# A transformer layer on eight cores: the router's product with x turned round, its mixed weights made between attention steps, first gathers issued a stage earlier, stage ends without a GpSimd drain

**Profiler page.** One profiled execution on the slowest core, in us unless ns is written; L12 is line 12 of the kernel. 1 busy time (PEld: TensorE's weight loads), 2 busy tenths in 40 slices (PEclk: granted clock), 3 DMA queues, 4 the chain that ended last, 5 costly groups with the idle time before them and its releaser, 6 DMA issues. The chain is left out here.

```text
span 1471.4 us, 32096 instructions; the slowest of 8 cores (1432.2 to 1471.4 us)
## 1 busy us (share of the span) xinstructions
PE 1191.9 (81%) x11335; PEld 690.5 (47%) x11335; DVE 728.2 (49%) x1604; ACT 761.8 (52%) x1035; POOL 427.9 (29%) x468
## 2 busy tenths in 40 slices
PE   0899997999999969993999988987645999998500
PEld 0344443666666624442665545444422455666400
DVE  2476662556565661113415446678852333333288
ACT  2254445999999912222868888997201222222132
POOL 0244442111111101111002222443634355555210
PEclk9999998999999989996858898999866999999855
DMA  9566543566565537776446765755215578999697
GB/s 181 134 156 138 132 92 57 75 82 78 73 81 81 74 60 79 79 84 116 114 87 114 130 107 94 139 80 117 65 57 192 202 237 284 317 303 330 215 328 319
DMA packets 75535, 209.17 MB, mean 142 GB/s; under 512 B 12396, under 2 KB 19436, under 8 KB 67184
## 3 DMA queue, kind: packets, MB, share of 16 engines
q0 software_dynamic: 55936, 153.14, 51.3%
q1 hardware_dynamic: 19440, 53.91, 11.8%
HBM read 240.84 MB, written 84.41 MB: 221 GB/s over the span
## 5 line engine op out<-in xcount | busy, mean ns | idle before, releaser
L1262 ACT ACTIVATE s_PTf<-pair 128x1024 bf16<-128x1024 f32 (+1 forms) x288 | 273.4, 1001 | 65.7 <-PE pair L371 58.8
L352 ACT ACTIVATE s_PT<-pair 128x1024 bf16<-128x1024 f32 (+1 forms) x288 | 261.5, 1032 | 6.3 <-PE pair L371 5.8
L371 PE MATMUL pair<-s_QT,s_KT 64*128 64x256 bf16 (+1 forms) x2304 | 239.6, 286 | 26.7 <-ACT s_PTf L1262 9.6
L843 PE MATMUL bank<-s_V,s_PT 128*128 128x129 bf16 x2240 | 177.6, 222 | 5.8 <-DVE s_PT L362 5.7
L843 PEld LDWEIGHTS bank<-s_V,s_PT 128*128 128x128 bf16 x2240 | 128.2, 98 | 65.1 <-issue 64.5
L1514 PE MATMUL bank<-s_Vp,s_PTf 128*128 128x65 bf16 x2240 | 131.9, 207 | 16.1 <-DVE s_PTf L362 10.9
L1514 PEld LDWEIGHTS bank<-s_Vp,s_PTf 128*128 128x128 bf16 x2240 | 95.8, 105 | 87.2 <-issue 87.1
L371 PEld LDWEIGHTS pair<-s_QT,s_KT 64*128 64x128 bf16 x2304 | 76.3, 95 | 112.8 <-issue 76.7
L317 PE MATMUL bank<-s_Oflat,s_hT 128*128 128x512 bf16 x512 | 122.1, 383 | 0.0
L1305 DVE TENSOR_TENSOR s_Vp<-s_V,s_eb 128x1040 bf16<-128x1040 bf16 (+1 forms) x80 | 94.5, 1216 | 7.7 <-PEq L882 7.7
L1693 ACT ACTIVATE s_sg<-pair 128x288 f32<-128x288 f32 (+7 forms) x64 | 28.2, 444 | 124.3 <-PE pair L317 110.6
(11 more groups left out here) (289 smaller groups left out, 1944.8 us busy)
## 6 DMA issues: line engine op xcount, KB each, us to landing
s_Oflat<-xb SPq DMA_DIRECT2D x36, 512.0 KB, 5.4
wg_scratch<-wg POOLq DMA_DIRECT2D x64, 256.0 KB, 5.2
wu_scratch<-wu POOLq DMA_DIRECT2D x64, 256.0 KB, 5.2
wd_scratch<-wd POOLq DMA_DIRECT2D x64, 256.0 KB, 5.0
s_xT<-xT SPq DMA_DIRECT2D x16, 512.0 KB, 5.2
out<-s_xgT SPq DMA_DIRECT2D x16, 512.0 KB, 8.4
hm_scratch<-s_hmb SPq DMA_DIRECT2D x16, 256.0 KB, 2.3
s_wdb<-ys_scratch POOLq DMA_DIRECT2D x4, 1024.0 KB, 21.7
```

The lines of the kernel that those rows point to most:

```text
L352: e.activation(out=PT[:, g % RING, :].rearrange("p (z n) -> p z n", z=2)[:, :, 0:n], in_=pairs[g % 2][:, :].rearrange("p (z n) -> p z n", ...
L371: mm = e.matmul(out=banks[2 * (g % 2) + z][:, k * 256:(k + 1) * 256 - q0], lhsT=KT[64 * z:64 * z + 64, kb // 8, st["d"], (kb % 8) * 128:(k ...
L843: mm = e.matmul(out=banks[4 + 2 * (u % 2) + z][:, q * 129:(q + 1) * 129], lhsT=PT[:, g % RING, at0:at0 + 128], rhs=V[:, st["kb"] + k, st[" ...
L1262: e.activation(out=PT[:, g % RINGF, :].rearrange("p (z n) -> p z n", z=2)[:, :, 0:n], in_=pairs[g % 2][:, :].rearrange("p (z n) -> p z n", ...
```

**Starting point.**

| what | value |
|---|---|
| time, median of 3 runs | 1486.4 us (1476.93 to 1535.84) |
| profiled execution: its own time / its span | 1473.06 us / 1471.4 us |
| spans of the eight cores | 1432.2 to 1471.4 us |
| granted TensorE clock, mean of a core | 0.897 to 0.926 |
| TensorE matmul busy | 1191.9 us (81%) |
| TensorE weight load busy | 690.5 us (47%) |
| ScalarE busy | 761.8 us (52%) |
| VectorE busy | 728.2 us (49%) |
| GpSimd busy | 427.9 us (29%) |

**Computes.**

```python
h = rmsnorm(x);  proj = h @ w_in
o_d = differential attention (4 heads);  o_f = forgetting attention (8 heads)
x = x + concat(o_d, o_f) @ w_out
hm = rmsnorm(x)
g_logits = hm @ wg_r + bg_r            # 4 groups
e_logits = hm @ we_r + be_r            # 16 experts; top group, then top 2 in it
for e in range(16):
    y += combine[:, e] * (silu(hm @ w_gate[e]) * (hm @ w_up[e])) @ w_down[e]
out = rmsnorm(x + y)
```

**Modification.**

`x` jobs: x was the stationary operand (128x128 float32, loaded for every chunk) and the 20 router columns streamed. Now the 20 columns are stationary and 256 tokens stream, so 8 matmuls serve two tiles; the result is 20 x 256, is copied to SBUF, and two small matmuls (`back`) turn it round. The `x` jobs also get the urgency of their pair of tiles in place of the lowest. The mixed weights' jobs `m` are assumed to have their data 20 us after the block starts, so the scheduler no longer puts them first; the refill of `wo` waits for other steps. The first four token gathers move to the end of the fourth block. All five blocks end without the drain of GpSimd's queue. The temporary of the norm is halved, and the norm runs in two halves.

```diff
-        job("DVE", ("evac", u), 0.75, [("value", g)] + [("evac", u - 1)] * (u >= 1))
+        job("DVE", ("evac", u), 0.75, [("value", g)] + [("evac", u - 1)] * (u >= 1) + [("o", 2 * (5 - st["i"]) + 1)] * (st["i"] <= 5))
+    job("SP", ("wot", 0), 0.1, [])
     for k in range(8):
-        job("PE", ("m", k), 0.5, [("m", k - 1)] * (k >= 1), 0.0)
+        job("PE", ("m", k), 0.5, [("m", k - 1)] if k else [("wot", 0)], -10.0)
+    job("SP", ("wo", 0), 0.1, [("m", 7)])
...
-            job("PE", ("x", p, k), 0.47, ([("x", p, k - 1)] if k else [("xt", p), ("m", 7)] + [("x", p - 1, 3)] * (p >= 1)), 100.0 + p)
-        job("DVE", ("keep_x", p), 0.25, [("x", p, 3)])
+                job("PE", ("x", n, k), 0.48, [("x", n, k - 1)] * (k >= 1) + [("xt", n, k // 4)] * (k % 4 == 0) + [("back", n - 1)] * (n >= 1 and k == 0), 2 * n + 0.2)
+            job("DVE", ("keep_g", n), 0.45, [("x", n, 7)] + [("keep_x", n - 1)] * (n >= 1))
+            job("PE", ("back", n), 0.7, [("keep_g", n)], 2 * n + 0.1)
+            job("DVE", ("keep_x", n), 0.25, [("back", n)])
...
-                ready[n] = max(done[a] + (6.0 if a[0] in ("xt", "home") else ...
+                ready[n] = max(done[a] + (20.0 if a[0] in ("wot", "wo") else 6.0 if a[0] in ("xt", "home") else ...
...
-                    with nc.Block() as block:
+                    with nc.Block(no_gpsimd_drain=True) as block:     # all five blocks
...
-                                e.wait_ge(s["powered"], 18 + 4 * c)
+                                e.wait_ge(s["powered"], 22 + 2 * c)
                                 e.dma_start(out=wo[:, c, :], in_=w_out[:, c, :]).then_inc(wo_in, 16)
...
-                                e.tensor_scalar(out=hmf[:], in0=x2t[tk], scalar1=ssc[:, tk:tk + 1], scalar2=None, op0=ALU.mult).then_inc(hmf_ok, 1)
-                                e.tensor_tensor(out=hmb[:], in0=hmf[:], in1=gbf[:], op=ALU.mult).then_inc(hmb_ok, 1)
+                                for hf in range(2):
+                                    half = slice(512 * hf, 512 * hf + 512)
...
+                                    e.tensor_scalar(out=hmf[:], in0=x2t[tk][:, half], scalar1=ssc[:, tk:tk + 1], scalar2=None, op0=ALU.mult).then_inc(hmf_ok, 1)
...
                             weight_rows(e, wgb_d, 0, wg0, w0_in[0])
                             weight_rows(e, wub_d, 0, wu0, w0_in[1])
+                            e.wait_ge(hm_out, 16 * 16)
+                            e.wait_ge(index_ok, 2)
+                            for t in range(4):
+                                token_rows(e, t)
...
-                                for c in range(2 * k, 2 * k + 2):
-                                    mm = e.matmul(out=bank[:, 0:20], lhsT=xT[p % 2][:, c, :], rhs=grw[:, c, :], start=(c == 0), stop=(c == 7))
+                                mm = e.matmul(out=bank[0:20, 0:256], lhsT=grw[:, c, :], rhs=xT[c // 4][:, c % 4, :], start=(c == 0), stop=(c == 7))
...
+                                for q in range(2):
+                                    mm = e.matmul(out=bank[:, 256 + 20 * q:276 + 20 * q], lhsT=GT[n % 2][0:20, 128 * q:128 * q + 128], rhs=idf[0:20, :],
...
-                        for t in range(4):
-                            token_rows(e, t)
                         down_weights(0)
```

More of the change, by code:

```diff
@@ L114, in job @@
         engine[key], cost[key], urgent[key] = eng, us, urgency
-        needs[key] = [a for a in after if a in engine or a[0] in ("value", "evac", "place", "tell", "project", "norm", "logit", "exp", "score")]
+        needs[key] = [a for a in after if a in engine or a[0] in ("value", "evac", "place", "tell", "project", "norm", "logit", "exp", "score", "o")]
     first_of = {st["u"]: g for g, st in reversed(list(enumerate(steps)))}
@@ L137, in order_work @@
         home = [("score", 30 + 60 * (p // 2))] if p < 4 else [chunks[sum(len(weigh_chunks(i)) for _, i in units[:8 * (p // 4)]) - 1], ("score", last_of[8 * (p // 4) - 1])]
-        job("SP", ("xt", p), 0.5, [("x", p - 2, 3)] * (p >= 2))
         job("SP", ("home", p), 0.5, home)
-        for k in range(4):
-            job("PE", ("x", p, k), 0.47, ([("x", p, k - 1)] if k else [("xt", p), ("m", 7)] + [("x", p - 1, 3)] * (p >= 1)), 100.0 + p)
-        job("DVE", ("keep_x", p), 0.25, [("x", p, 3)])
+        if p % 2 == 0:
+            n = p // 2
+            for h in range(2):
+                job("SP", ("xt", n, h), 0.5, [("x", n - 1, 4 * h + 3)] * (n >= 1))
+            for k in range(8):
+                job("PE", ("x", n, k), 0.48, [("x", n, k - 1)] * (k >= 1) + [("xt", n, k // 4)] * (k % 4 == 0) + [("back", n - 1)] * (n >= 1 and k == 0), 2 * n + 0.2)
+            job("DVE", ("keep_g", n), 0.45, [("x", n, 7)] + [("keep_x", n - 1)] * (n >= 1))
+            job("PE", ("back", n), 0.7, [("keep_g", n)], 2 * n + 0.1)
+            job("DVE", ("keep_x", n), 0.25, [("back", n)])
         job("PE", ("o", p), 0.65, [("evac", a)] + [("o", p - 1)] * (p >= 1) + [("logit", p - 2)] * (p >= 2), p + 0.5)
@@ L154, in order_work @@
         job("DVE", ("take", p), 0.3, [("logit", p)] + [("log", p - 2)] * (p >= 2))
-        job("DVE", ("log", p), 0.5, [("take", p), ("root", p), ("keep_x", p)] + [("log", p - 1)] * (p >= 1))
+        job("DVE", ("log", p), 0.5, [("take", p), ("root", p), ("keep_x", p // 2)] + [("log", p - 1)] * (p >= 1))
         if p % 4 == 3 and p < 15:
@@ L174, in reader @@
             return ("add", p, key[2] // 4)
-        return {"m": ("keep_m", 0), "x": ("keep_x", p), "o": ("keep_o", p), "logit": ("take", p), "rank": ("place", p, 0),
+        return {"m": ("keep_m", 0), "x": ("keep_x", p), "back": ("keep_x", p), "o": ("keep_o", p), "logit": ("take", p), "rank": ("place", p, 0),
                 "tell": ("keep_table", p)}[kind]
@@ L221, in order_work @@
         else:
-            order[e].append(k + (bank.get(("place", k[1], 0) if k[0] == "place" else k),))
+            order[e].append(k + (bank.get(("place", k[1], 0) if k[0] == "place" else ("keep_x", k[1]) if k[0] == "keep_g" else k),))
         now[e] = done[k] = t + cost[k]
@@ L252, in build @@
     maskf_d = din("maskf", [128, 2, 1024], BF16)
+    identf_d = din("identf", [128, 20])
     perm_d = din("perm", [128, 512], BF16)
@@ L740, in build @@
                     units, steps, last_of = paired
-                    with nc.Block() as block:
+                    with nc.Block(no_gpsimd_drain=True) as block:
                         @block.sync
@@ L1070, in build @@
                     gbf = sb(c1, "gbf", [128, 1024], F32)
-                    xT = [sb(c1, "xT%d" % i, [128, 8, 128], F32) for i in range(2)]
+                    xT = [sb(c1, "xT%d" % i, [128, 4, 256], F32) for i in range(2)]
+                    GT = [sb(c1, "GT%d" % i, [128, 256], F32) for i in range(2)]
                     mix3 = sb(c1, "mix3", [128, 8, 60], BF16)
                     taken_l = [sb(c1, "taken%d" % i, [128, 20], F32) for i in range(2)]
-                    hmf = sb(c1, "hmf", [128, 1024], F32)
+                    hmf = sb(c1, "hmf", [128, 512], F32)
                     mix = hmf[:, 0:160].rearrange("p (c n) -> p c n", c=8)
@@ L1126, in build @@
                     x_kept = sem(c1, "x_kept")
+                    idf = sb(c1, "idf", [128, 20], F32)
                     hinted = sem(c1, "hinted")
@@ L1148, in build @@
                     picked = sem(c1, "picked")
-                    widx_ok = sem(c1, "widx_ok")
+                    index_ok = sem(c1, "index_ok")
                     xg_zero = sem(c1, "xg_zero")
@@ L1183, in home, with turned_x @@
                                 fetch(p)
[L1185 to L1190, removed]
+                            def turned_x(n, h):
+                                if n >= 1:
+                                    e.wait_ge(x_done, 3 * (n - 1) + h + 1)
+                                e.dma_start(out=xT[h][:].rearrange("p c t -> p (c t)"), in_=xT_d[2 * (7 - n) + h]).then_inc(xT_in[h], 16)
+                            for job in order["SP"]:
+                                kind, p = job[0], job[1]
+                                if kind in ("wot", "wo"):
+                                    continue
                                 if kind == "xt":
-                                    turned_x(p)
+                                    turned_x(p, job[2])
                                 elif kind == "home":
@@ L1196, in _ @@
                                     store(p)
-                                if (kind, p) == ("xt", 2):
+                                if job[0:3] == ("xt", 0, 1):
+                                    e.dma_start(out=idf[:], in_=identf_d).then_inc(const_in, 16)
                                     e.dma_start(out=gbf[:], in_=g_ffn.broadcast_to([128, 1024])).then_inc(const_in, 16)
@@ L1213, in norm @@
                                 if p == 0:
-                                    e.wait_ge(const_in, 16 * 7)
+                                    e.wait_ge(const_in, 16 * 8)
                                 e.wait_ge(rooted, p + 1)
```

(60 more changed lines are left out.)

12 lines of the change are left out of this document (6 added, 6 removed).

**Estimate beforehand.** TensorE's in-order list was taken to bound the fourth block's start and tail, with TensorE and ScalarE nearly full between. Gains 13 + 5 + 6 + 5 + 6 - 2 = 33 us took 1486.4 to about 1453 us, range 1428 to 1480.

**Outcome.** Change in run time: -3.2%.

The kernel is faster: 1434.77 us (median of 4 runs, 1428.23 to 1437.87) against 1483.26 us before. The ratio is 0.9681, with a 95% interval of 0.9624 to 0.9738. In some executions, whatever the kernel, the cores of one die run longer at a lower clock, and ratios and comparisons here leave such executions out (one of the four before, 1535.84 us). The profiled execution took 1428.23 us, its span is 1426.7 us.

A forecast was written before the change was run, and what follows sets the result against it.

The forecast's parts named there:

- the x term: Fourth block, x @ R matmuls: TensorE busy about 30 us instead of 48.26, of which 5 us counted as gain.
- nothing certain for a better clock: Fourth block, x @ R matmuls: no certain gain counted for a higher TensorE clock.
- The start: Start of the fourth block: nearly all of TensorE's 15.40 us wait for w_out's transpose goes, about 13 us gained.
- The tail: End of the fourth block: x jobs ahead of the last tiles' work run earlier, 6 us gained.
- The block ends: Indices to first gather, 7.2 us: moving gathers and omitting the drain save 5 us; drains at other block ends, 6 us.
- the other drains: Block ends other than the fourth's: leaving out the drain saves 6 us for all of them together.
- The 2 us of loss to more transfers: Near the step into the experts, more transfers at once, and more small VectorE waits: 2 us lost together.
- The way to slower: Fourth block: new x matmuls hold clock 0.50 some 150 us more, costing about 65 us, ending at 1518; slower chance 0.04.

**Why the prediction was right, and where it was not.**

The prediction was 1453 us, 33 us less than before, "faster by over 2%", in a range of 1428 to 1480. Measured were 1434.77 us, 48.5 less by the medians. Direction and range held. The sum did not hold in all its terms: the largest cause had been counted at next to nothing. That the direction held rests on this cause: with all of the change in but the old x matmuls (x @ R) kept in form and order, the kernel took 0.990 of the time of before (two times on each side), which is no "faster by over 2%". So far the right direction was luck.

**The main cause** is the granted clock of TensorE in the attention part of the fourth block (from its first transfer to its last exp). Before, six of eight cores spent some 40 to 60 us of it at 0.50, which is 1.2 GHz; on core 2 TensorE was busy 20.00 of 20 us in it and ScalarE only 13. Their attention part took 349.7 us in the mean, that of the two cores without that stretch 327.7, in the same execution. What kept the clock down were the old x matmuls, 20 columns streaming behind each 128x128 float32 weight load. What set the fall off was, as far as the traces tell, an idle gap of TensorE (no run made one on purpose): the six cores had one of 0.78 to 1.60 us just before, the two others none above 0.55 us. With only the new x form, its order and the norm in halves, the kernel took 0.985 of the time of before (0.969 to 1.002, not clear of noise) and the clock stood at 1.00 from 740 to 780 us on all cores. What shows it is another run: with the old loads kept, but each x matmul streaming its columns five times over, no core stayed down (the worst came back 10 us after a wait of 4.24 us), and the attention part fell from 344.2 to 330.5 us (means of the cores) although more was computed. With the whole change but the old x matmuls, halved stretches were back and the fourth block was 30.7 us longer.

**The step that failed** is the size of the x term, with its half-sentence "nothing certain for a better clock". The prediction worked out that the new matmuls would keep TensorE busy 30 us in place of 48, and counted 5 us of the gain. They keep it busy 37.0 us, and some 5 more for turning the result. At full clock they save nothing: a job of the old form took 0.60 us for its four records (instructions in the trace), one of the new form 0.61 us for its two, and there are 64 of each. Of the 48 us about 38 are the price at full clock (an estimate: 256 records at 4.20 us for 28), and the other 10 are the lower clock (28 records took 6.94 us at 0.50). The prediction had these two figures, and read them as a cost of the x matmuls alone; the halved clock was a cost that they put on everything beside them, scores and values too (0.61 us for four score matmuls in place of 0.39). What the clock gave was 14 to 22 us of the attention part: 13.7 with five times the columns, 17.3 when the old x matmuls were put back into the whole change, 18.6 with the new ones alone and the longer wait at the block's start counted out, 22.0 between the cores of before.

The Trainium skill, in "TensorE: Matmul & The Clock Gate", section "Part 1: The HAM clock gate", says that the gate's monitor sets the clock "based on how busy the PE has been recently". The trace agrees in so far as an idle gap came before each of the six falls in the kernel before. It does not agree if busy is what the profile calls busy: a TensorE that it shows 100% busy, 13.7 of 20 us of it with weight loads beside the matmuls, stayed at 0.50, and more streamed columns behind the same loads brought the clock back.

**The start.** TensorE's wait of 15.40 us for w_out's transpose was to go, for 13 us. The wait went (1.1 to 2.9 us are left), and with the mixed weights' jobs moved between attention steps, and nothing else, the attention part was 16.6 us shorter. But alone this made the kernel only 0.6% faster (0.9939, 0.9890 to 0.9988), for the tail grew by 13.6 us: what does not fit between attention steps is done behind them. Together with the new x matmuls the gain stays: the tail is 70.5 us with both and 66.5 with the new x matmuls alone. The term's size was about right for the whole change, and its independence of the x term was not.

**The tail.** 6 us were expected from x matmuls that leave it. The tail is 70.5 us after and 69.9 before. On the slowest core the last 16 x records still run at 1011 to 1015 us, 25 us behind the last exp at 986.8. The step failed for the whole change: the new x matmuls alone shortened the tail by 3.4 us, and the mixed weights' move took that back. Against the tail of about 84 us that the other parts make with the old x matmuls, the new ones save 13 us; whether by their form, their order or the norm in halves, no run shows.

**The block ends.** 5 us were expected from the indices to the gather, and they are 5.0 (5.9 to 0.9); the span behind the indices, which holds this way, is 5.1 us shorter. 6 us were expected from the other drains, and the fourth block starts 4.7 us earlier. Single executions differ by a few us here: four kernels with the drains start it at 674.5 to 678.0 us (means of the cores), three without at 669.8 to 672.1. Both terms held within that. The 2 us of loss to more transfers were not measured by themselves.

**The way to slower**, that new x matmuls with 20 of 128 columns of the array in use would hold the clock down for 150 us more, did not come: after, no core stays at 0.50 in the attention part. It was right that x matmuls can hold the clock down, and it named the wrong form: the one with 20 columns streaming does it, the one with 20 columns stationary does not.

In sum: 33.7 us from the attention part (expected 18), -0.6 from the tail (expected 6), 4.7 and 5.1 from the block ends (expected 6 and 5), and 2 expected as a loss: 42.9 us in the mean of the cores against 33 forecast. The time goes by the slowest core, which of before was one with the halved stretch (1471 us, where the two spared cores ended at 1432 and 1433), and of after is not.

**What to carry to other kernels.**

Where TensorE is 100% busy and its granted clock is 0.50, price the clock first: compare cores of the same run with and without it, and look for matmuls that stream few columns behind full weight loads, and for the idle gap in front. Turn them round, or let them stream more; here the kernel that streamed columns that nobody reads was no slower (0.989 of before, two times on each side). A gain in one stretch of a list in fixed order is only kept if the work that it displaces has somewhere to go: look at the tail in the same trace.

**What the runs showed that was not expected.**

- At clock 0.50 with the old x matmuls TensorE does not win its clock back for 40 to 60 us while fully busy; on core 2 it comes back when they thin out (0.93 from 780 to 800 us, with 5 records of them in place of 24 to 28). With the whole change a gap of 3.04 us halves the clock on core 1 too, at 743 us, and it is back at 749 us, with no x matmul near.
- Whether a core falls into it differs from core to core in one execution: with the same program, cores 1 and 6 had 1.00 from 700 to 780 us, the others 0.50 to 0.86 in parts of it. The difference that the trace shows is the gap of 0.78 to 1.60 us that only the others have. On two of them the profile puts it down to the transfer of an x tile; for the four others it shows no wait. The spans of before scatter by 39 us (1432 to 1471), those of after by 33 (1394 to 1427), so the clock is not all of the scatter.
- A float32 weight load of 128x20 took 98 ns, one of 128x128 at full clock 192 ns. The Trainium skill, in "TensorE: Matmul & The Clock Gate", section "LDWEIGHTS (loading the stationary operand)", says that the time goes by the columns loaded; the trace agrees in direction, not in proportion.
- Leaving out the drain at the block ends made the next wait for a transfer longer: 15.4 to 18.9 us on core 2.
